# Two-block transformer kernel: the first input projection of each scan goes ahead of the step widths, and projections and convolutions are reordered around the widths' chain

## The edit

In both layers TensorE starts with `front(0, 0)`, which now takes the shifted chunks as they come, and then projects the step widths. After the sums' columns and `front(0, 1)` it also does `front(0, 2)` before the transposes of the widths, and `front(0, 3)` in place of `front(0, 2)` between the transposes and the cumulative sums. The weight stream, the `center`s of ScalarE and the `conv`s of VectorE follow: `conv(0, 0)` comes ahead of the widths' chain, `conv(0, 2)` ahead of the tables. The definitions of VectorE's helpers move up unchanged.

```diff
@@ weight_tiles: the order of the weight stream
-        col(("dt", l), wi, SSD_DT, 64)
         for g in range(NG):
...
             for t in front_order(l, g):
                 col(("ssd", l, g, FRONT[t]), wi, at[t])
+                if g == 0 and t == 0:
+                    col(("dt", l), wi, SSD_DT, 64)
@@ ScalarE
+                center(0, 0)
                 act.wait_ge(dt_dve, 9 * l + 1)
                 A(e[:, 0:S], ax[:, 0:S], ACT.Exp, scale=-1.0).then_inc(dt_act, 1)
-                center(0, 0)
                 center(0, 1)
+                center(0, 2)
                 act.wait_ge(dt_pe, 6 * l + 2)
...
-                center(0, 2)
                 act.wait_ge(dt_pe, 6 * l + 6)
@@ TensorE
-                def front(g, t):
+                def front(g, t, ready=None):
...
-                    product([("ssd", l, g, FRONT[t])], PS[b][:, 0:n], lambda k: xnT[:, k, 0:n])
+                    product([("ssd", l, g, FRONT[t])], PS[b][:, 0:n], lambda k: xnT[:, k, 0:n], ready=ready)
...
+                front(0, 0, shifted("f20" if l else "down1"))
                 w = tile(("dt", l))
-                ready = shifted("f20" if l else "down1")
                 for c in range(KC):
-                    ready(c)
                     for f in range(2):
                         last = mm(PS[4][64 * f:64 * f + 64, 0:S], w[:, c, 0:64], xnT[:, c, f * S:(f + 1) * S],
                                   start=c == 0, stop=c == KC - 1)
                 give(last, ("dt", l))
                 pe.drain()
                 pe.sem_inc(dt_pe, 1)
-                front(0, 0)
                 ada_columns(*GAP["f20" if l else "down1"])
                 front(0, 1)
+                front(0, 2)
                 pe.wait_ge(dt_dve, 9 * l + 3)
...
-                front(0, 2)
+                front(0, 3)
                 pe.wait_ge(dt_act, 5 * l + 3)
...
-                for t in range(3, 6):
+                for t in range(4, 6):
                     front(0, t)
@@ VectorE
+                conv(0, 0)
                 r = lambda t: t[:, 0:S]
                 dve.wait_ge(dt_pe, 6 * l + 1)
                 V.tensor_scalar(r(xb), PS[4][:, 0:S], small[:, l:l + 1], None, ALU.add)
...
                 adds(*GAP["f20" if l else "down1"])
-                conv(0, 0)
                 conv(0, 1)
+                conv(0, 2)
                 dve.wait_ge(dt_pe, 6 * l + 4)
...
                 V.tensor_tensor(tabs[:, 1, :, :], tabs[:, 1, :, :], tabs[:, 0, :, :], ALU.mult).then_inc(dt_dve, 1)
-                conv(0, 2)
                 conv(0, 3)
```

More of the change, by code:

```diff
@@ L2089, in _ @@
                 xb, ax, e, den, z, w2, tot, csr = dtw
[L2090 to L2116, removed]
                 order = YORDER[l]
@@ L2170, in masked @@
                         .then_inc(ssd[l, "mready"], 1)
-                adds(*GAP["f20" if l else "down1"])
                 def rope(h):
@@ L2187, in _ @@
                 conv(0, 0)
+                r = lambda t: t[:, 0:S]
+                dve.wait_ge(dt_pe, 6 * l + 1)
+                V.tensor_scalar(r(xb), PS[4][:, 0:S], small[:, l:l + 1], None, ALU.add)
+                dve.drain()
+                V.scalar_tensor_tensor(out=r(ax), in0=r(xb), scalar=-1.0, in1=r(xb), op0=ALU.mult, op1=ALU.max)\
+                    .then_inc(dt_dve, 1)
+                dve.wait_ge(dt_act, 5 * l + 1)
+                V.tensor_scalar(r(den), r(e), 2.0, None, ALU.add)
+                dve.drain()
+                V.reciprocal(r(den), r(den))
+                dve.drain()
+                V.tensor_tensor(r(z), r(e), r(den), ALU.mult)
+                dve.drain()
+                V.tensor_tensor(r(w2), r(z), r(z), ALU.mult)
+                dve.drain()
+                V.tensor_scalar(r(e), r(w2), 1.0 / 17, None, ALU.mult)
+                for k in (15, 13, 11, 9, 7, 5, 3):
+                    dve.drain()
+                    V.scalar_tensor_tensor(out=r(e), in0=r(e), scalar=1.0 / k, in1=r(w2), op0=ALU.add, op1=ALU.mult)
+                dve.drain()
+                V.scalar_tensor_tensor(out=r(e), in0=r(e), scalar=1.0, in1=r(z), op0=ALU.add, op1=ALU.mult)
+                V.tensor_scalar(r(xb), r(xb), 0.0, None, ALU.max)
+                dve.drain()
+                V.scalar_tensor_tensor(out=r(xb), in0=r(e), scalar=2.0, in1=r(xb), op0=ALU.mult, op1=ALU.add)\
+                    .then_inc(dt_dve, 1)
+                dve.drain()
+                V.tensor_scalar(r(ax), r(xb), small[:, 2 + l:3 + l], -1.0, ALU.mult, ALU.mult).then_inc(dt_dve, 1)
+                adds(*GAP["f20" if l else "down1"])
                 conv(0, 1)
+                conv(0, 2)
                 dve.wait_ge(dt_pe, 6 * l + 4)
```

## The program it belongs to

```python
def ssd_inputs(xbc_raw, dtf_raw, dtb_raw, conv_w, conv_b, dt_bias_f, dt_bias_b):
    xbc = dwconv_silu(xbc_raw, conv_w, conv_b)      # x, B, C
    xs, bm, cm = jnp.split(xbc, [SSD_D_INNER, SSD_D_INNER + SSD_GROUPS * SSD_STATE], axis=-1)
    ...
    dt_f = jax.nn.softplus((dtf_raw + dt_bias_f).astype(jnp.float32))
    dt_b = jax.nn.softplus((dtb_raw + dt_bias_b).astype(jnp.float32))
    return xs, bm, cm, dt_f, dt_b

def ssd_chunked(x, dt, a, bm, cm, h0, need_y):
    ...
    cs = jnp.cumsum((dt * a.astype(f32)).reshape(b, nc, SSD_CHUNK, g, r), axis=2)
    decay_to_end = jnp.exp(cs[:, :, -1:] - cs)
    ...

h_l = modulate(xl, norm_mix_g[l], mod_l[0], mod_l[1])   # the normalized, shifted input
ql, kl, vl, zl, xbcl, dtfl, dtbl, gal, gsl = in_proj_split(h_l @ w_in)
```

## Baseline

| | |
|---|---|
| time, median of 3 | 2796.86 us (2796.52 to 2799.76) |
| the profiled execution | 2799.97 us, span 2798.1 us |
| TensorE matmul (PE) busy | 2755.9 us, 98% |
| TensorE weight load (PEld) | 1745.3 us, 62%, over the matmuls |
| VectorE (DVE) | 1070.9 us, 38% |
| ScalarE (ACT) | 735.0 us, 26% |
| GpSimd (POOL) | 315.2 us, 11% |
| chain that ended last | PE 94% |
| granted TensorE clock | 0.997 of full speed |
| start of the scan, layer 0 and layer 1 | near 434 us and 1887 us of the span |

### Its profile

One profiled execution on the slowest core, in us unless ns is written; L12 is line 12 of the kernel. 1 busy time (PEld: TensorE's weight loads), 2 busy tenths in 40 slices (PEclk: granted clock), 3 DMA queues, 4 the chain that ended last, 5 costly groups with the idle time before them and its releaser, 6 DMA issues.

```text
span 2798.1 us, 30431 instructions
## 1 busy us (share of the span) xinstructions
PE 2755.9 (98%) x11816; PEld 1745.3 (62%) x11816; DVE 1070.9 (38%) x2072; ACT 735.0 (26%) x1709; POOL 315.2 (11%) x326
## 2 busy tenths in 40 slices
PE   8899999999999999999999999999999999999998
PEld 6778884555556665444444444445666677888887
DVE  1432234777776334311244300016666732212101
ACT  2430003666665333000010000003554522101100
POOL 4000000232332120100000000001221222000000
PEclk9999999999999999999999999999999999999999
DMA  9356665433441211233345522235434322467552
GB/s 254 92 148 192 184 198 161 109 97 100 106 110 50 60 54 53 83 90 90 98 150 151 158 75 76 76 95 140 115 104 109 91 68 76 134 182 211 151 152 81
DMA packets 518974, 330.39 MB, mean 118 GB/s; under 512 B 15296, under 2 KB 485680, under 8 KB 518832
## 3 DMA queue, kind: packets, MB, share of 16 engines
q1 hardware_dynamic: 507600, 296.10, 37.4%
q0 software_dynamic: 10784, 31.46, 4.7%
q10 hardware_dynamic: 448, 0.89, 0.1%
HBM read 327.06 MB, written 1.34 MB: 117 GB/s over the span
## 4 chain that ended last, share of the span: by engine, by line
PE 94%; ACT 2%; DVE 1%; PEld 1%; issue 1%; DMA 1%; DVEq 0%; PEldq 0%; ACTq 0%
PE ps L1052 65%; PE ps L1677 6%; PE ps L1535 4%; PE ps L1526 4%; PE ps L1517 3%; PE ps L1501 2%; PE ps L1638 2%; PE ps L1478 1%; PE ps L1661 1%; PE ps L1650 1%; PE ps L1367 1%; DMA BIG<-bias_lines 1%; ACT xnT L685 1%; PE ps L1464 0%; PE ps L1299 0%
## 5 line engine op out<-in xcount | busy, mean ns | idle before, releaser
L1052 PE MATMUL ps<-xnT,W 128*128 128x256 f32 (+1 forms) x3392 | 1106.4, 485 | 4.3 <-DVE TMP L2129 1.9
L1052 PEld LDWEIGHTS ps<-xnT,W 128*128 128x128 f32 x3392 | 640.5, 190 | 433.3 <-issue 374.7
L1052 PE MATMUL ps<-BIG,W 128*128 128x256 f32 (+1 forms) x2464 | 756.8, 468 | 0.0
L1052 PEld LDWEIGHTS ps<-BIG,W 128*128 128x128 f32 x2464 | 467.6, 190 | 279.7 <-issue 243.3
L2129 DVE SCALAR_TENSOR_TENSOR TMP<-ps,prmT,TMP 128x510 f32<-128x510 f32 (+3 forms) x256 | 181.4, 713 | 38.2 <-ACT TMP L833 23.8
L2165 DVE SCALAR_TENSOR_TENSOR TMP<-TMP 128x128 f32<-128x128 f32 x384 | 162.3, 494 | 41.2 <-ACT TMP L869 41.2
L1677 PE MATMUL ps<-xnT,W 128*128 128x512 f32 (+1 forms) x512 | 171.3, 488 | 1.3 <-DVE TMP L2265 1.3
L665 ACT ACTIVATE xnT<-hT 128x512 f32<-128x512 f32 (+1 forms) x48 | 25.0, 523 | 547.8 <-DVE hT L2058 463.5
L2058 DVE SCALAR_TENSOR_TENSOR hT<-ps,modc,hT 128x256 f32<-128x256 f32 x48 | 21.8, 481 | 360.0 <-PE ps L1052 360.0
L1677 PEld LDWEIGHTS ps<-xnT,W 128*128 128x128 f32 x512 | 95.8, 190 | 66.4 <-issue 58.7
L569 POOL DMA_DIRECT2D cs_rows<-BIG x2 | 1.1, 564 | 1159.9 <-DVE BIG L2190 1159.9
(11 more groups left out here) (299 smaller groups left out, 2274.8 us busy)
## 6 DMA issues: line engine op xcount, KB each, us to landing
W<-in_w_in SPq DMA_DIRECT2D x188, 512.0 KB, 4.1
W<-in_w_mlp SPq DMA_DIRECT2D x128, 512.0 KB, 4.0
W<-in_ada_w SPq DMA_DIRECT2D x96, 512.0 KB, 3.8
BIG<-cs_rows POOLq DMA_DIRECT2D x96, 256.0 KB, 4.7
W<-in_w_ssd_o SPq DMA_DIRECT2D x32, 512.0 KB, 3.9
W<-in_w_gate SPq DMA_DIRECT2D x22, 512.0 KB, 5.2
W<-in_w_up SPq DMA_DIRECT2D x22, 512.0 KB, 3.9
W<-in_w_down SPq DMA_DIRECT2D x16, 512.0 KB, 4.1
```

The costliest lines, as they stand in the source:

```text
L1052: last = mm(dst, w[:, c, 0:m], rhs(k), start=k == 0, stop=k == total - 1)
```

## Timing with the edit

The kernel needs nearly the same time, 0.18% less.

| | before | after |
|---|---|---|
| time, median of 18 runs each, side by side | 2801.41 us (2796.52 to 2801.99) | 2795.43 us (2791.66 to 2798.56) |
| the profiled execution | 2799.97 us, span 2798.1 us | 2794.03 us, span 2792.2 us |
| TensorE matmul busy | 2755.9 us, 98% | 2752.9 us, 99% |
| granted TensorE clock | 0.997 | 0.997 |

The ratio is 0.9982, with a 95% interval of 0.9976 to 0.9989: 0.18% faster, 5.0 us of 2801.41, between 3.1 and 6.7; the two medians themselves lie 6.0 us apart. The forecast of 2791.4 us was 0.9981 of the 2796.86 us from which it started, so the size of the gain was met, while 2795.43 us lies outside the stated 2789.5 to 2794.6.

What follows compares the result with a forecast made beforehand. TensorE was taken to bound the kernel, busy almost without a break through both scan starts. Gains of 4.7 and 0.8 us, 5.5 us (0.20%), taken off 2796.86 us, gave 2791.4 us, between 2789.5 and 2794.6.

Steps and rivals of the forecast that it cites:

- first term: Start of both layers' scans: widths' short matmuls, no longer held back, take 3.9 instead of 6.26 us; about 2.4 us a layer.
- second term: Layer 1's projections: one convolution instead of two holds TensorE, wait falls from 1.63 to 0.9 us; 0.8 us won.
- The sum of 5.5 us: Both layers' scan starts: 4.7 us from the short matmuls plus 0.8 us from layer 1's convolution wait, 0.20%.
- two projections cover the widths' chain: Start of the scan: VectorE's 10.4 us chain, beginning some 5 us later, is covered by two projections of 7 us.
- The way to a slower kernel: Both layers' first masks: broadcast of the cumulative sums late, TensorE stands, about 2803 us; slower given 0.05.

## Looking back

### Why the size of the gain came out and the time did not

**The main cause of the gain: the shifts of the input no longer hold back short matmuls.** TensorE's first work on the normalized input goes at the pace of ScalarE, 6.49 us for eight chunks. Before, this was the projection of the step widths, which took 6.26 us there and takes 3.95 us when its input is ready. Now it is an input projection that needs 6.97 us anyway and took 7.03 us. With the later projections in the same order in both kernels, the swap (with the first convolution ahead of the widths' chain) is worth 2.17 us a layer: from the first product of the scan to the first transposes of its group 0, the old kernel with only the later projections and convolutions reordered took 52.30 us in layer 0 and 42.93 us in layer 1, and the whole change 50.13 and 40.76 us. The prediction's first term, about 2.4 us a layer for short matmuls that are no longer held back, was right in mechanism and 0.2 us high: the next work behind the widths started 3.95 and not 3.9 us after them, the first projection took 7.03 in place of 6.97 us, and the small matmuls behind the widths had their successor 0.88 us after their start, where it was 0.81 us before.

The 64-column form itself bears this out: 32 matmuls of 64 x 256 took 3.67 us, 16 of 128 x 256 took 3.62 us, so two halves of the array's columns worked side by side. The Trainium skill, TensorEngine Tiling (Array Packing), section Overview, says that for a small dimension of at most 64 the tiling gives up to 2 times the speed; by that the trace agrees.

**The second term, misread: a shorter convolution, not one in place of two, in front of a late projection of layer 1.** The prediction had TensorE wait 1.63 us for two convolutions in a row, 5.27 us, and took half of that, 2.6 us, for the one that would be left; by that 0.8 us were won and 0.9 us of wait stayed. The trace of the old kernel shows that TensorE waited for the first of the two alone: it has 512 tokens, takes 3.21 us and ends at 1923.88, and the fifth projection starts at 1923.94. After the change that convolution is done ahead of the tables, and what stands between the tables and TensorE is the one of 256 tokens, 2.16 us, in front of the sixth projection. It is 1.05 us shorter; the wait left was 0.60 us and the gain 1.03 us. With the reordering alone in the old kernel, layer 1's stage fell from 43.96 to 42.93 us and layer 0's stayed at 52.30.

The sum of 5.5 us met the measured 5.37 us partly by luck: the first term was 0.4 us too high over both layers, the second 0.2 us too low and for a reason that does not hold.

**That two projections cover the widths' chain: right, and the part on which the gain depends.** The chain ended at 455.54 us and the transposes that need it started at 459.76. With only one projection ahead of them TensorE waited 2.51 us in layer 0 and 2.18 us in layer 1, and in that one trace the two stages (52.92 and 43.88 us) were together 0.5 us longer than before: all of the gain gone. With only the first projection moved ahead of the widths and every other order left as it was, where also the first convolution stands behind the chain, the kernel took 2812.40 us against 2800.86, 11.5 us more than before (ratio 1.0041, 1.0026 to 1.0055).

**The way to a slower kernel, a late broadcast of the cumulative sums to all partitions: not seen.** The sums leave with one projection less before the scan's first group, 7 us in layer 0 and 3.5 us in layer 1; the prediction put a full wait for them at about 2803 us, while these 10.5 us added to its forecast give 2801.9. TensorE shows no new wait in group 0 of either layer, and the 1400.07 and 867.16 us behind the two changed stages are those of before within 0.01 us.

**The step that failed: the time from which the gain was taken off.** The prediction counted 5.5 us down from 2796.86 us, the median of three runs. Eighteen runs of that kernel, these three among them, had a median of 2801.41 us, 4.55 us higher, and the change came to 2795.43 us; the forecast of 5.5 us taken off 2801.41 gives 2795.9. The three were an unlucky draw: they held the only two of the eighteen below 2799 us, 2796.52 and 2796.86. The three runs themselves (2796.52 to 2799.76) and the profiled execution beside them (2799.97) lay up to 3.5 us apart, and the range of 5 us was laid as if only the change could move the time.

Two traces of the unchanged kernel show where executions differ: 2799.97 against 2801.63 us, with 1.77 us of difference ahead of 434 us and every later stage equal within 0.1 us. The granted clock from 150 to 155 us was 0.72 in one and 0.50 in the other, and one group of matmuls there took 4.91 or 6.12 us. Over the six traces of this case, whose kernels share that part, it took from 431.3 to 436.5 us. Not all of this is clock: in the two shortest, 431.31 and 431.50 us, TensorE waited 0.54 and 0.96 us near 35 us, where it waited 3.18 to 3.73 us in the other four. With a lead of 431.50 in place of 434.63 us the traced 2799.97 us of the kernel before would be 2796.84 us, an estimate close to its two low runs. That these runs have their lead there is likely, but no such run of the kernel before was traced.

### What to carry to other kernels

Where a normalization feeds TensorE chunk by chunk, put there the product that needs as long per chunk as the normalization does, and the narrow product behind it; then see whether what hangs on the narrow product is still covered, since here one projection in place of two ahead of the transposes took the whole gain back. A wait of TensorE can cost more than its length: with only the first projection moved, 4.6 us of waiting cost 7.7 us in layer 0 with the slow matmuls behind it. Where a row of the profile sums several instructions, cut the window between them before saying which one an engine waited for. For a change of a few us, forecast the difference, and widen the range of the time by the spread that runs of the same kernel show.

### What the runs showed of the hardware

A granted clock of one half (1.2 of 2.4 GHz) followed short waits of TensorE inside an otherwise full stream of matmuls: with two waits of 2.08 and 2.55 us and only 0.66 us of small transposes between them, 16 matmuls took 10.13 instead of 7.03 us. With one projection in place of two ahead of the transposes, a single wait of 2.18 us was followed by it (8.21 us), one of 2.51 us was not (7.03 us). The Trainium skill, TensorE: Matmul & The Clock Gate, section Part 1: The HAM clock gate, says that a hardware monitor sets the clock by how busy the array has lately been, that the states are half and full, and that where the switch falls varies from run to run. The traces agree: behind the two waits of layer 0 every stretch shown stands at 0.50 or 1.00 but the one in which the clock rose (0.80), and from 150 to 155 us, in a part that all kernels share, the granted clock was 0.50, 0.72 and 1.00 in three traces. Of two traced executions of the unchanged kernel, the second was 0.69 us ahead of the first at 121 us and 1.76 us behind it at 160 us, with the half clock in between: 2.45 us, nearly half of what the change was worth.
